# One mean product instead of three in three RMS norms of a one-core transformer kernel

## What was changed

For three norms, the one behind the latent attention and the ones in front of the two cross attentions, squares 6 and 7 are added to the running sum on VectorE as well. An add for the last square stands at the end of VectorE's loop, behind the add for square 6, and one mean product of two passes on the full sum is left; square_act now waits for the add before it where it waited for a mean product's read.

```diff
+        def one_mean(spec):
+
+            return spec[0] in ("n1f", ("x", 0), ("x", 1))
+
         def summed_squares(spec):
             tiles = residual_tiles(spec)
             out = []
             for i, (n, t0, tn) in enumerate(tiles):
-                out.append(bool(0 < n < DT - 2 and i and tiles[i - 1] == (n - 1, t0, tn)))
+                out.append(bool(0 < n < (DT if one_mean(spec) else DT - 2) and i and tiles[i - 1] == (n - 1, t0, tn)))
             return out
...
         def residual_dve(key, groups, g, spec, early=()):
...
                 square_sum_dve(spec, n - 1)
                 if raw(spec) and n:
                     raw_dve(spec, n - 1)
+            if one_mean(spec):
+                square_sum_dve(spec, DT - 1)
...
         def mixout_dve(l):
...
                 square_sum_dve(hnorms["x", l], n - 1)
+            square_sum_dve(hnorms["x", l], DT - 1)
```

## The program it belongs to

```python
def rmsnorm(x, g):                       # rmsnorm_2 is the same with the gain outside the cast
    y = x * lax.rsqrt(jnp.mean(x * x, axis=-1, keepdims=True) + EPS)
    return y * g

# layer 1 of the first block: the norm behind the latent attention ("n1f")
x = x + g1 * mla_mixer(...)
x = x + g2 * conv_ffn(rmsnorm(x, norm_ffn) * (1 + sc2) + sh2, ...)

# each layer l of the second block: the norm in front of the cross attention ("x", l)
x = x + y @ w_out[l]
x = x + memory_cross_attention(rmsnorm_2(x, norm_cross[l]), mem_n, w_q_x[l], w_kv_x[l], w_o_x[l])
```

## Baseline

| | before |
|---|---|
| median of three runs | 3816.22 us |
| the profiled execution, its own time | 3814.43 us |
| its span in the trace | 3812.6 us |
| TensorE (PE) busy | 3723.8 us, 98% |
| VectorE (DVE) busy | 2060.8 us, 54% |
| ScalarE (ACT) busy | 1437.8 us, 38% |
| mean products of all norms (L721) | 84 passes, 36.6 us, TensorE idle 7.0 us before them |
| adding squares on VectorE (L658) | 39 adds, median 0.682 us |

### One profiled run, no edit

How to read it: one execution, slowest core, us unless ns; L and a number is a source line. 1 busy time by engine, 2 the same in 40 slices (tenths; PEclk the granted TensorE clock), 3 DMA queues, 4 the chain that set the end, 5 groups by cost and what they waited for, 6 DMA issues and landing times.

```text
span 3812.6 us, 48709 instructions
## 1 busy us (share of the span) xinstructions
PE 3723.8 (98%) x19696; PEld 2915.2 (76%) x19696; DVE 2060.8 (54%) x3220; ACT 1437.8 (38%) x2373; POOL 87.0 (2%) x135
## 2 busy tenths in 40 slices
PE   7999999999999999999999999999999999999999
PEld 6787888888866657887777687688877766877887
DVE  4554464554543346556986444643379664455334
ACT  4333332222345433334344453422234445443222
POOL 0000000000000000001000000000010000000000
PEclk9999999999999999999999999999999999999999
DMA  6322534333210023333222122333332212323331
GB/s 208 115 78 61 160 105 123 95 117 105 73 46 21 26 72 100 93 96 108 96 86 78 56 92 96 89 94 97 89 112 92 78 56 94 105 67 100 100 100 56
DMA packets 395116, 346.16 MB, mean 91 GB/s; under 512 B 11984, under 2 KB 357584, under 8 KB 394768
## 3 DMA queue, kind: packets, MB, share of 16 engines
q1 hardware_dynamic: 387936, 321.71, 27.6%
q0 software_dynamic: 6960, 21.34, 2.0%
HBM read 330.96 MB, written 2.10 MB: 87 GB/s over the span
## 4 chain that ended last, share of the span: by engine, by line
PE 85%; DVE 7%; ACT 4%; issue 2%; DMA 1%; POOL 1%; DVEq 0%; ACTq 0%; POOLq 0%
PE ps L488 54%; PE ps L499 5%; PE ps L501 4%; PE ps L500 4%; DVE WL L426 1%; PE ps L2610 1%; PE ps L2632 1%; PE ps L839 1%; PE ps L2205 1%; PE ps L2192 1%; ACT WH L418 1%; DMA arena_m<-arena_m 1%; PE ps L721 1%; PE ps L3356 1%; PE ps L3357 1%
## 5 line engine op out<-in xcount | busy, mean ns | idle before, releaser
L426 DVE TENSOR_TENSOR WL<-ring,WH 128x2048 fp32r<-128x2048 f32 (+2 forms) x239 | 492.9, 2062 | 313.2 <-ACT WH L418 313.0
L418 ACT CAST WH<-ring 128x2048 fp32r<-128x2048 f32 (+2 forms) x239 | 411.0, 1720 | 425.5 <-PE ps L488 319.7
L488 PE MATMUL ps<-MH,WH 128*128 128x512 f32 x976 | 380.0, 389 | 2.7 <-DVE WL L426 1.4
L488 PE MATMUL ps<-MH,WL 128*128 128x512 f32 x976 | 379.7, 389 | 0.0
L488 PE MATMUL ps<-ML,WH 128*128 128x512 f32 x976 | 379.7, 389 | 0.0
L488 PE MATMUL ps<-IH,WH 128*128 128x512 f32 (+1 forms) x892 | 329.6, 370 | 4.8 <-DVE X L1862 2.9
L488 PE MATMUL ps<-IL,WH 128*128 128x512 f32 (+1 forms) x892 | 326.4, 366 | 0.0
L488 PE MATMUL ps<-IH,WL 128*128 128x512 f32 (+1 forms) x892 | 325.8, 365 | 0.0
L499 PE MATMUL ps<-MH,WH 128*128 128x512 f32 x768 | 320.9, 418 | 2.4 <-DVE WL L426 2.4
L501 PE MATMUL ps<-MH,WL 128*128 128x512 f32 x768 | 301.6, 393 | 0.0
L500 PE MATMUL ps<-ML,WH 128*128 128x512 f32 x768 | 300.4, 391 | 0.0
(11 more groups left out here) (350 smaller groups left out, 6923.6 us busy)
## 6 DMA issues: line engine op xcount, KB each, us to landing
ring<-in_w_in SPq DMA_DIRECT2D x62, 1024.0 KB, 5.1
ring<-in_w_ada SPq DMA_DIRECT2D x48, 1024.0 KB, 7.8
ring<-in_ffn_w_up SPq DMA_DIRECT2D x88, 512.0 KB, 5.0
ring<-in_w_gu SPq DMA_DIRECT2D x88, 512.0 KB, 5.0
ring<-in_ffn_w_down SPq DMA_DIRECT2D x28, 768.0 KB, 4.7
ring<-in_w_down SPq DMA_DIRECT2D x28, 768.0 KB, 4.4
ring<-in_gla_w_in SPq DMA_DIRECT2D x24, 512.0 KB, 3.9
arena_m<-arena_m POOLq DMA_DIRECT2D x72, 128.0 KB, 3.0
```

The source lines that it names most:

```text
L418: nc.scalar.copy(split_slot(key, WH), raw_slot(key)).then_inc(act_done, mark("act", ("rounded", k)))
L426: nc.vector.tensor_tensor(split_slot(key, WL), raw_slot(key), split_slot(key, WH).bitcast(F32), ALU.subtract).then_inc(dve_done, mark("dve ...
L488: m = nc.tensor.matmul(out, l, r, start=(i == 0), stop=(i == len(pairs) - 1))
```

## Expected

TensorE was taken to bound the kernel, except behind each norm's last tile, where a chain through residual add, square and mean product does. Delays of 2 x 1.35 + 1.0 = 3.7 us gave 3819.9, stated as 3820.0 us, between 3817.0 and 3823.5.

## Timing with the edit

Run time stayed within half a per cent, up by 0.22%.

The changed kernel takes 3824.2 us (median of 17 runs, 3819.66 to 3825.49) against 3815.37 us (17 runs, 3810.55 to 3816.77): 8.8 us more, a ratio of 1.0022 with a 95% interval of 1.0016 to 1.0028. The forecast was 3820.0 us, between 3817.0 and 3823.5 us: 3.8 us more than the 3816.22 us it started from.

The account below looks back on a forecast made before the run.

Parts of the forecast that it names:

- the chain: Behind each norm's last output tile: residual add of tile 7, its square, last mean product, then other work and normed products.
- the two removed products lay in the shadow of the chain: At each norm, two of three mean products were said to be hidden; before cross attention they fill a 1.88 us wait.
- the adds lengthen the chain: Adds of squares 6 and 7 start the last mean product 1.35 us later per cross norm, 1.0 us in the latent.
- later waits might absorb the delay: After the norms, VectorE and weight loads get ahead while TensorE stands: 3816 us, not slower; no separate chance given.
- TensorE's own work behind the wait takes as long as before: Behind the last mean product, the memory's keys were only taken to start as much later; no extra time was added.
- standing 3.5 to 4.8 us might cost more: TensorE's restart after standing could cost more than the wait: 3824 us and above; slower by over 0.2% had chance 0.10.
- The sum: Delay over the three norms: 2 x 1.35 + 1.0 = 3.7 us, so 3819.9 us, given as 3820.0.

## Looking back

### Why the prediction was wrong

**The main cause.** The change cost 8.8 us, from 3815.37 to 3824.2 us. About 3.8 us are two adds put on the chain behind the last tile of three norms; the rest, some 5 us, is TensorE's clock, which fell from 2.4 to 1.2 GHz because the change emptied the engine while it waited. With the change as it is and TensorE kept at work by extra products during that wait, the clock stayed full at all three norms and the kernel took 3818.82 us, 1.0013 times the 3813.77 us measured beside it (interval 1.0004 to 1.0022), where the change took 1.0022 times (1.0016 to 1.0028). These intervals meet, so the split rests on the traces too: from the residual add of tile 7 to the first normed product the three norms together took 25.27 us before, 34.48 us with the change and 29.03 us with the change and the extra products. So in these executions 3.76 us are chain and 5.45 us are clock. The clock's share is no fixed price: in another execution, of a kernel in which only the order of the adds in the cross norms was altered, the latent norm took 10.12 us over that stretch in place of 8.95 us, with a mean clock of 0.66 in place of 0.83 over 10 us.

**That the two removed products lay in the shadow of the chain: right.** With them left out and no add put in, a cross norm in which the clock stayed full took 9.08 us over that stretch, where it was 9.09 us before. For the latent norm no run shows it alone, since the clock fell there.

**That the adds lengthen the chain by 1.0 us in the latent norm and 1.35 us in each cross norm, 3.7 us in all: right.** At full clock, with the extra products, it was 1.00, 1.39 and 1.37 us.

**That later waits might absorb the delay, the forecast's way to no loss: they did not.** From the first normed product of the second cross norm to the end the kernel took 426.2 us before and 426.3 us after.

**That TensorE's own work behind the wait takes as long as before: wrong.** This is the step that failed. The sum held every duration of TensorE constant and moved only its starts, so the restart was put at nothing, without a reason; that standing 3.5 to 4.8 us might cost more was named, and left to a tenth of the chance. In the first cross norm the stretch grew by 4.29 us: 1.39 us chain; 0.91 us from the mean product's start to that of the memory's keys (1.87 instead of 0.96 us); 1.99 us from the keys to the first normed product (8.71 instead of 6.72 us). In the second one the mean product still ran at full clock, and the keys alone lost 1.69 us. In the latent norm 0.85 us were lost beside the chain's 1.00 us.

**Why removing work made it worse.** The products that did nothing for the chain filled TensorE's wait. Leaving them out, with no add put in, was enough for the clock to fall in two of the three norms. Before, it stood for 0.33 us in front of the cross norm's last product; after, for 3.44 us, and for 4.73 us in the latent norm. The Trainium skill, "TensorE: Matmul & The Clock Gate", Part 1, states two levels for this clock, 1.2 and 2.4 GHz, of which the lower is the default and activity releases the higher; the trace of the changed kernel agrees as to the two levels, with 1.00 while the engine works through and 0.50 from 2366 to 2370 us after it stood.

**What could have been read beforehand.** The profile page's row of clocks prints 9 (90% or more) in all 40 slices of the kernel before, but a slice is 95 us long. Asked for 4 us at a time, the same trace shows 0.68 and then 0.50 between 96 and 104 us, behind a wait of 1.79 us, and 0.57 at 2988 us, behind one of 1.69 us. TensorE already lost its clock there, behind waits shorter than the ones that the change was about to make.

### What to carry to other kernels

Before work is taken from an engine that waits, add up how long it will then stand: here each wait of 2.05 to 4.73 us on TensorE behind which the clock fell cost up to 2.9 us again in the work that followed. Move a sum to VectorE only where it isn't the last link in front of TensorE; what matters is the time from the last tile to the first product that needs the result, not the number of products. Read the granted clock in windows of a few microseconds round each wait, since an average over a long slice hides a fall, as the slices of 95 us did here.

### What the runs showed of the hardware that was not expected

The length of the wait alone doesn't decide whether the clock falls. With the two mean products left out it fell after 2.05 us of standing in one cross norm and stayed full after 2.05 us in the other, in the same execution. Before the change it stayed full at the latent norm (1.83 us), and fell after 1.79 and 1.69 us elsewhere. The first of these places, near 96 us, lies in work that no run altered: in four of the five profiled executions the clock fell there after 1.60 to 1.87 us, and in the fifth, that of the changed kernel, it stayed full after 1.78 us. After 2.78 us and more, it fell in all of the seven cases seen; after the waits of 1.0 to 1.51 us between two products it fell in none, in any of the five traces. Waits of 0.86 to 1.30 us, with extra products ahead of them, cost no clock in the three places. The fall also needn't show in the first product: in the second cross norm of the changed kernel the two passes of the mean product took 1.12 us, as at full clock, and only the products behind them were slow.
